# Weight chunks at phase borders subtracted in four pieces, and a head's end in another order

### Which function is being tuned?

```python
for i in range(DEPTH):
    x = layer_norm(ALPHA * x + 0.5 * swiglu_ffn(x, ffn1_w_gu[i], ffn1_w_d[i]), ...)
    y, s = gla_mixer(...) if i % 2 == 0 else gdn_mixer(...)
    x = layer_norm(ALPHA * x + y, ...)
    x = layer_norm(ALPHA * x + 0.5 * swiglu_ffn(x, ffn2_w_gu[i], ffn2_w_d[i]), ...)

def gdn_mixer(...):                       # gla_mixer ends in the same way
    o, s = gated_delta_recurrence(q, k, v, g, beta, s0, chunk)   # outputs, new states
    o = rms_norm(o, norm_g) * silu(z)     # per head: scale by 1/rms, then gate
    return o @ w_o, s
```

### What was edited?

Three edits: `pool_chunk` subtracts a chunk in four instructions of two k-slices each instead of one; the scaling of a head's outputs is done in two halves, each with its own signal, in both mixers, and TensorE waits for a half ahead of its five transposes; in the delta-rule mixer VectorE adds into the sample states ahead of the scaling, one addition before and one after the step that precedes ScalarE's root.

```diff
 def pool_chunk(pool, c):
     pool.wait_ge(hi_ready.sem, hi_ready.at(c))
-    pool.tensor_tensor(lo_slot(c), by_k(raw[:, c % 2, :]), hi_slot(c).bitcast(F32), ALU.subtract)\
-        .then_inc(lo_ready.sem, lo_ready.by)
+    for k in range(0, KT, 2):
+        ins = pool.tensor_tensor(lo_slot(c)[:, k:k + 2, :], by_k(raw[:, c % 2, :])[:, k:k + 2, :],
+                                 hi_slot(c)[:, k:k + 2, :].bitcast(F32), ALU.subtract)
+    ins.then_inc(lo_ready.sem, lo_ready.by)
...
 # TensorE, end of a GLA head (the delta-rule head has the same edit, with v for d)
-                pe.wait_ge(gla["on"].sem, gla["on"].at(h))
                 pe.wait_ge(gla["s_new"].sem, gla["s_new"].at(h, 1))
                 for d in range(2):
+                    pe.wait_ge(gla["on"].sem, gla["on"].at(h, d))
                     for t in range(TT):
                         mm = pe.transpose(pair[d][:, col(t)], a_o[:, t, d * P:(d + 1) * P], ident)
...
 # VectorE, end of a GLA head
-                dve.tensor_tensor(a_o, a_o, bc(a_std, 2 * P), ALU.mult).then_inc(gla["on"].sem, gla["on"].by)
+                for d in range(2):
+                    part = a_o[:, :, d * P:(d + 1) * P]
+                    dve.tensor_tensor(part, part, bc(a_std, P), ALU.mult).then_inc(gla["on"].sem, gla["on"].by)
...
 # VectorE, end of a delta-rule head
                 spread_values()
                 outputs(PT)
+                new_stream(0)
                 dve.wait_ge(gdn["osq"].sem, gdn["osq"].at(s, NU - 1))
                 dve.tensor_scalar(d_os, d_os, 1.0 / P, RMS_EPS, ALU.mult, ALU.add).then_inc(gdn["oss"].sem, gdn["oss"].by)
+                new_stream(1)
                 dve.wait_ge(gdn["ostd"].sem, gdn["ostd"].at(s))
                 dve.reciprocal(d_ors, d_ors).then_inc(gdn["ors"].sem, gdn["ors"].by)
                 dve.wait_ge(gdn["ors"].sem, gdn["ors"].at(s))
-                flat_o = d_o.rearrange("p t v n -> p (t v) n")
-                dve.tensor_tensor(flat_o, flat_o, bc(d_ors, P), ALU.mult).then_inc(gdn["on"].sem, gdn["on"].by)
-                new_stream(0)
-                new_stream(1)
+                for v in range(2):
+                    part = d_o[:, :, v, :]
+                    dve.tensor_tensor(part, part, bc(d_ors.rearrange("p (t v) -> p t v", v=2)[:, :, v], P), ALU.mult)\
+                       .then_inc(gdn["on"].sem, gdn["on"].by)
```

More of the change, by code:

```diff
@@ L930, in build @@
             s_zero=1, u_mm=NCK, o_mm=NCK, state=NCK, o=TT, qm=1, vx=1, su_mm=1, s_dec=1, s_new=2,
-            sq=1, ss=1, std=1, rs=1, on=1, og_mm=2, og=2, split=2, mid=1).items()}
+            sq=1, ss=1, std=1, rs=1, on=2, og_mm=2, og=2, split=2, mid=1).items()}
         a_pad = Signal("gla_params_padded")
@@ L1329, in build @@
             s_zero=1, ks_mm=PT, km=1, f_mm=1, w=TT, a=TT, ke=TT, tw_mm=TT, vn=TT, o_mm=TT, o=TT, su_mm=PT, state=PT,
-            vx=1, ssu_mm=1, s_dec=2, s_new=2, osq=NU, oss=1, ostd=1, ors=1, on=1, og_mm=2, og=2, split=2).items()}
+            vx=1, ssu_mm=1, s_dec=2, s_new=2, osq=NU, oss=1, ostd=1, ors=1, on=2, og_mm=2, og=2, split=2).items()}
         d_param = Signal("gdn_params_loaded", by=16)
@@ L1611, in body @@
                 parts(44, 48)
-                pe.wait_ge(gdn["on"].sem, gdn["on"].at(s))
                 pe.wait_ge(gdn["s_new"].sem, gdn["s_new"].at(s, 1))
                 for v in range(2):
+                    pe.wait_ge(gdn["on"].sem, gdn["on"].at(s, v))
                     for t in range(TT):
```

### What does the profiler show before the change?

One profiled execution on the slowest core, in us unless ns is written; L12 is line 12 of the kernel. 1 busy time (PEld: TensorE's weight loads), 2 busy tenths in 40 slices (PEclk: granted clock), 3 DMA queues, 4 the chain that ended last, 5 costly groups with the idle time before them and its releaser, 6 DMA issues.

```text
span 3089.0 us, 61340 instructions
## 1 busy us (share of the span) xinstructions
PE 2984.2 (97%) x25186; PEld 2843.7 (92%) x25186; DVE 1127.4 (36%) x2012; ACT 981.1 (32%) x1849; POOL 1208.0 (39%) x1388
## 2 busy tenths in 40 slices
PE   8999998999999999999999989999999979999997
PEld 8999997887999999999999988888988869999997
DVE  3111134334611111521111466777277656111115
ACT  2111126333421111421111365454355544111113
POOL 4444443222544444544444442222322205444442
PEclk9999999999999999999999999999999989999999
DMA  4222221222222222222222212221222212222222
GB/s 137 76 74 77 82 89 55 71 84 79 75 69 76 76 82 76 76 76 75 76 78 74 88 35 72 66 71 60 74 72 65 70 40 75 76 76 75 81 71 87
DMA packets 63469, 230.56 MB, mean 75 GB/s; under 512 B 8385, under 2 KB 12353, under 8 KB 59906
## 3 DMA queue, kind: packets, MB, share of 16 engines
q1 hardware_dynamic: 58050, 200.27, 20.1%
q10 hardware_dynamic: 5184, 26.74, 2.5%
HBM read 209.76 MB, written 17.22 MB: 73 GB/s over the span
## 4 chain that ended last, share of the span: by engine, by line
PE 68%; issue 21%; POOL 6%; DVE 3%; ACT 2%; POOLq 0%; ACTq 0%; DVEq 0%
PE gem L264 55%; POOL wl L322 6%; PE gem L775 5%; PE gem L473 4%; DVE work L639 1%; DVE msc L656 1%; PE msc L1015 1%; PE msc L1023 1%; PE msc L823 0%; ACT xh L528 0%; PE gem L823 0%; ACT x L533 0%; DVE work L662 0%; POOL xl L729 0%; DVE x L614 0%
## 5 line engine op out<-in xcount | busy, mean ns | idle before, releaser
L322 POOL TENSOR_TENSOR wl<-raw,wh 128x256 fp32r<-128x256 f32 x1248 | 996.9, 829 | 1642.8 <-ACT wh L292 1631.2
L292 ACT CAST wh<-raw 128x1024 fp32r<-128x1024 f32 x302 | 317.0, 1050 | 1356.7 <-PE gem L264 1337.7
L264 PE MATMUL gem<-xh,wh 128*128 128x320 f32 x2592 | 590.6, 309 | 0.7 <-POOL wl L322 0.7
L264 PE MATMUL gem<-xl,wh 128*128 128x320 f32 x2592 | 590.5, 309 | 0.0
L264 PE MATMUL gem<-xh,wl 128*128 128x320 f32 x2592 | 590.5, 309 | 0.0
L264 PEld LDWEIGHTS gem<-xh,wh 128*128 128x128 f32 x2592 | 433.3, 188 | 0.9 <-issue 0.9
L264 PEld LDWEIGHTS gem<-xl,wh 128*128 128x128 f32 x2592 | 433.3, 188 | 0.0
L264 PEld LDWEIGHTS gem<-xh,wl 128*128 128x128 f32 x2592 | 433.3, 188 | 0.0
L393 DVE TENSOR_TENSOR work<-work,gem 128x640 f32<-128x640 f32 x85 | 69.8, 821 | 964.4 <-PE gem L264 936.7
L775 PE MATMUL gem<-xh,wh 128*128 128x320 f32 x1056 | 271.0, 338 | 9.0 <-DVE xh L2143 9.0
L264 PE MATMUL gem<-hh,wh 128*128 128x320 f32 x1216 | 277.2, 309 | 0.2 <-DVE hl L1254 0.2
(11 more groups left out here) (321 smaller groups left out, 4008.6 us busy)
## 6 DMA issues: line engine op xcount, KB each, us to landing
raw<-wstream SPq DMA_DIRECT2D x368, 512.0 KB, 3.4
work<-gdn_s ACTq DMA_DIRECT2D x8, 1024.0 KB, 5.0
gdn_s_out<-work ACTq DMA_DIRECT2D x8, 1024.0 KB, 4.5
work<-gla_s ACTq DMA_DIRECT2D x4, 1024.0 KB, 5.0
gla_s_out<-work ACTq DMA_DIRECT2D x4, 1024.0 KB, 3.9
x<-x_in SPq DMA_DIRECT2D x2, 1280.0 KB, 8.0
y_out<-x SPq DMA_DIRECT2D x16, 160.0 KB, 1.8
gdn_p_out<-work ACTq DMA_DIRECT2D x8, 128.0 KB, 4.8
```

Source lines behind the costliest of these rows:

```text
L264: mm = pe.matmul(gem[:, par, s, 0:HALF], w, r[:, k, s * HALF:(s + 1) * HALF], start=(k == 0 and n == 0), stop=(k == kts - 1 and n == 2))
L292: act.copy(wh[:, par, :], raw[:, par, :]).then_inc(hi_ready.sem, hi_ready.by)
L322: ins = pool.tensor_tensor(wl[:, par, q], raw[:, par, q], wh[:, par, q].bitcast(F32), ALU.subtract)
```

### How long did it take before?

| | before |
|---|---|
| median of 3 runs | 3094.04 us (3091.8 to 3094.66) |
| profiled execution, its own time | 3090.81 us |
| span of the profile | 3089.0 us |
| PE busy | 2984.2 us, 97% |
| DVE busy | 1127.4 us, 36% |
| ACT busy | 981.1 us, 32% |
| POOL busy | 1208.0 us, 39% |
| mean granted TensorE clock | 0.988 of full speed |

### Did it help?

The edit hardly moved the run time (+0.45%).

The changed kernel takes 3107.23 us (median of 6 runs, 3102.54 to 3110.09) against 3094.35 us (6 runs, 3091.8 to 3097.89): a ratio of 1.0045, 95% interval 1.0034 to 1.0055, so 10.5 to 17 us slower. The profiled execution took 3107.91 us.

A forecast was written before the change was run, and what follows sets the result against it. The prediction took TensorE to bound the kernel, busy 2984.2 of 3089.0 us, so only its waits count. Its terms, 5.6 - 0.4 + 2.7 - 0.8, summed to +7.1 us, or 3101 us, range 3095 to 3105.

The forecast's parts named there:

- the price of a delta-rule head's end: Ends of the eight delta-rule heads: +5.6 us for a late product in seven, -0.4 in the last.
- The cast's slip: Delta-rule head's end: ScalarE's cast of the next weight chunk slips from 2069.81 to about 2071.5 us.
- The gain that was set against it: Delta-rule head's end: additions come before the scaling, whose first half alone releases the transposes; about 0.44 us a head goes.
- The size of the late product: Delta-rule head's end: TensorE's product on the next chunk starts about 0.8 us later in seven heads, +5.6 us.
- The last delta-rule head: End of the last delta-rule head: it needs no next weight chunk, so it gains, -0.4 us.
- The borders: Three borders into an FFN: GpSimd's chunk pair in pieces grows by about 0.9 us and this passes through, +2.7 us.
- The GLA end: Last GLA head: half of a 1.49 us scaling leaves the path, -0.8 us.

### Why was the prediction right in direction and too small?

The forecast was 7.1 us more, 3101 us in a range of 3095 to 3105; measured were 12.9 us more, 3107.23 us. The main cause of the slowdown is the delta-rule head's new order, and in it the place of one short step. The 0.17 us step that ScalarE's root waits for came behind the first addition into the sample states; ScalarE's next work behind the root is the cast of the chunk that TensorE needs next, so the cast, and GpSimd's subtraction after it, started 1.63 us later. With the order of the scaling and the additions put back, and everything else as in the changed kernel, it took 3091.3 us, a ratio of 1.0001 to the kernel before (0.9991 to 1.0010), against 1.0045 for the full change. With only that step moved back ahead of the additions it took 3094.0 us, a ratio of 1.0010 (1.0001 to 1.0020): about 11 of the 14 us that the full ratio comes to.

The step that failed is the price of a delta-rule head's end: the prediction put 5.2 us on all eight (0.8 us in each of seven, 0.4 won in the last), and the trace shows 11.8, with 2.5 more in the products behind the last one.

- **The cast's slip was right.** The prediction had the cast start 1.7 us later; measured, 1.63.
- **The gain that was set against it failed.** It was that the first half of the scaling would release TensorE's transposes 0.44 us earlier. Worked from the 1.49 us of the whole scaling, a half should take about 0.8, and it does where GpSimd stands still: 0.82 us each in the GLA heads. But in the delta-rule heads GpSimd's late subtraction began 0.03 us before the scaling, and the halves took 2.67 us together. The transposes started 5.34 us after the state products instead of 5.31, and their second half waited another 0.44 us. The lateness is not the only reason: with the root's step put back in front, GpSimd began on time, 1.58 us ahead of the scaling, and the halves still took 2.51 us, since behind the additions the scaling stands within the 3.41 us of the subtraction. The transposes then started only 0.21 us earlier than in the kernel before, and the next product 0.45 later. The prediction had moved the scaling and GpSimd's work to new times and not asked which of the other engine's instructions each would run beside.
- **The size of the late product failed with it.** TensorE's next projection product was to start 0.8 us later in each of seven heads; measured, 1.26 to 1.55 in the first six. In the third head it is 1.54: 0.45 that is left when the root's step is back in front, and 1.09 from the late cast. The subtraction, too, was put at its old 3.44 us; beside the two halves its four pieces ended 3.98 us after they began, and the product waited 0.61 us for them after the already late transposes. The seventh head was counted and did not lose so (0.29): its next work needs no chunk.
- **The last delta-rule head was to need no such chunk and to win 0.4 us; that was wrong.** It waited 0.51 us for a chunk already before. Changed, TensorE waited 3.44 us, the next product came 2.52 us later, and the products after that ran at the lower granted clock, 8.03 us for 36 instead of 5.51. This head alone lost about 5 us.
- **The borders were right.** The pair of weight chunks that GpSimd subtracts at a border takes 5.63 us in pieces instead of 4.79, and the three borders into an FFN grew by 0.81 to 0.85 us each, predicted 0.9. With the pieces alone the kernel took 3091.1 us, a ratio of 1.0003 (0.9993 to 1.0012); in that run's trace 0.41 us comes back in each of three FFN tails and 0.43 is lost in each of two mixer tails, of which the prediction saw little on the path.
- **The GLA end was undersized.** The prediction counted half a scaling in the last GLA head, 0.8 us won. In the trace the output projection behind that head starts 3.21 us earlier (777.90 instead of 781.11 us), 0.35 of it won ahead of the heads. The halved scaling won 0.73 us in the last head, as predicted, but also 0.33 in each of the other three; with the pieces alone those three took as long as before. The split of that head's output into a high and a low part, VectorE's two instructions behind the gate, fell from 1.54 and 2.92 us to 0.61 and 1.25. With the pieces alone it fell as far, and the projection started only 0.62 us earlier; so most of the 3.21 needs the halves.

Halving the scaling is not what cost: with one whole scaling in the new place the kernel took 3105.9 us, a ratio of 1.0050 (1.0034 to 1.0067). What is left with the step moved back, about 3 us, fits the scaling beside GpSimd: in that trace the next products come 3.15 us later over the eight heads, 0.46 or 0.47 in most and 0.83 in the last. That was read from the trace and not isolated by a run.

Run to run, a profile also differs by some us in the start of the delta-rule phase and between two heads, where the granted clock falls now and then; with one profile of each, the 2.2 us that the change seems to lose between heads can't be told from that; in the traces of the four other runs the same sum lies between 2.2 us less and 1.3 us more than before.

### What carries over to other kernels?

Before moving work ahead of a short step on one engine, follow what that step releases on the next engine's program order: here the 0.17 us step held up a root of ten columns, the root a cast that had nothing to do with it, and the cast a chunk for the busiest engine. And an instruction moved in time gets a new neighbour: look up what GpSimd does beside VectorE at the new time, and price both as they run side by side, not alone: a half of the scaling took 0.82 us alone and about 1.35 beside GpSimd.

### What did the runs show of the hardware?

An fp32 multiplication of 640 columns on VectorE with both inputs in SBUF took 0.82 us in the GLA heads and up to 1.40 us in the delta-rule heads, where GpSimd was subtracting. Durations of the halves (min/median/max ns), GLA, then delta-rule, changed kernel:

```profile
L1236 DVE TENSOR_TENSOR work<-work,small x8: 815/820/826, 595.8 to 769.7; 128x640 f32<-128x640 f32 x8
...
L2084 DVE TENSOR_TENSOR work<-work,gq x16: 818/1350/1404, 1906.1 to 2554.8; 128x640 f32<-128x640 f32 x16
```

GpSimd paid as well: of the four pieces of 128 x 256 in the third delta-rule head the first took 0.74 us and the second, beside the scaling, 1.31. An addition with one input in PSUM took 1.22 us beside GpSimd or not. The Trainium skill, "SBUF — State Buffer", section "Who interferes with whom", states that a VectorE instruction with two SBUF inputs contends with a GpSimd instruction that reads SBUF, and the page's "Summary: rules for kernel authors" that the second one to issue is blocked until the first finishes. The traces agree: started 0.74 us ahead of GpSimd the whole scaling took 1.49 us in the kernel before, and GpSimd's first piece 1.36 instead of 0.74; started 0.08 us behind GpSimd, with one whole scaling in the new place, the scaling took 2.00.

Behind TensorE's wait of 3.44 us at the end of the last delta-rule head nine pairs of products ran at 0.74 us instead of 0.46, with a granted clock of 0.55 over 5 us, mostly the lower level of 1.2 GHz; where the same head waited 0.51 us, in the kernel before, the clock stayed at 1.00.
